# Attention's block mask moved from a product of its own into the free rows of the second rotary product

## The diff under test

The mask product is dropped. In its place the second rotary product (against `a_lo`) gets a query operand of its own, `second[h]`, and the rows in which `a_lo` was zero carry the mask: the query operand has a row of ones over the first 64 queries of a block, one row per block, and the key operand has -2^93 over the last 64 keys of that block in the same row. The mask rows are made once: VectorE clears three tiles at the start and writes 16 pieces of 32 x 64 later, GpSimd copies the key's rows into `a_lo` (two copies of 32 x 512). For every pair ScalarE copies the rounded rotary query into the own rows of `second[h]` with four activations of 32 x 512.

```diff
@@ -71,9 +71,8 @@
 KN = QR + SEQ
 VV = KN + 2 * SEQ
 PT = [VV + TOK * 2 * VDIM, VV + TOK * 2 * VDIM + TOK * PT_STEP + P]
-MASK_Q = PT[1] + TOK * PT_STEP + P
-MASK_K = MASK_Q + P
-MID_TILES = (MASK_K + P) // SEQ
+MASK_K = PT[0]
+MID_TILES = -(-(PT[1] + TOK * PT_STEP) // SEQ)
 CKV = (HEADS - KKV) * SEQ
 
 
@@ -97,7 +96,7 @@
 TAIL_HI_AT, TAIL_LO_AT = ([FORMS_AT + n * TILE_BYTES for n in at] for at in ((10, 14, 2, 6), (12, 0, 4, 8)))
 MIX_AT = INNER_AT + 2 * KD * TILE_BYTES
 CONV_AT = HEAD_OUT_AT = (INNER_AT, INNER_AT + KD * TILE_BYTES)
-SIN_AT, SQ_AT, SOFTMAX_AT = (INNER_AT + (2 * KD + i) * TILE_BYTES for i in range(3))
+SIN_AT, SQ_AT, *SECOND_AT, SOFTMAX_AT = (INNER_AT + (2 * KD + i) * TILE_BYTES for i in range(5))
 ARENA = INNER_AT + KF * TILE_BYTES
 PI_BELOW = 3.1415925
 ROUND = 1.5 * 2.0 ** 23
@@ -204,6 +203,7 @@
         tail_hi, tail_lo = ([placed(f"{n}{k}", at, 2 * SEQ) for k, at in enumerate(ats)]
                             for n, ats in (("tail_hi", TAIL_HI_AT), ("tail_lo", TAIL_LO_AT)))
         mix = placed("mix", MIX_AT, 6 * SEQ, F32)
+        second = [placed(f"second{h}", SECOND_AT[h], SEQ) for h in range(2)]
         sin, sq = placed("sin", SIN_AT, SEQ, F32), placed("sq", SQ_AT, SEQ, F32)
         raw = [sb(f"raw{s}", SLOT) for s in range(2)]
         split_slots = [sb(f"split{s}", 2 * SLOT + (PHASE, PLACE)[s] // 4, F32R) for s in range(2)]
@@ -261,6 +261,8 @@
             return vec[:, ds(m + VEC[name], 1)] if not isinstance(m, int) else vec[:, VEC[name] + m:VEC[name] + m + 1]
 
         SWAPPED = ((slice(0, ROPE), slice(ROPE, P)), (slice(ROPE, P), slice(0, ROPE)))
+
+        OWN, OTHER = ([[slice(half + g * HALF, half + (g + 1) * HALF) for half in (0, ROPE)] for g in order] for order in ((0, 1), (1, 0)))
 
         def tap(t, m):
 
@@ -301,7 +303,9 @@
         rms_done = sem("rms_done")
         silu_done = sem("silu_done")
         angles_ready, trig_done = sem("angles_ready"), sem("trig_done")
-        masks_made, ones_made, ident_made = sem("masks_made"), sem("ones_made"), sem("ident_made")
+        masks_cleared, query_mask, key_mask = sem("masks_cleared"), sem("query_mask"), sem("key_mask")
+        key_masked, second_ready = sem("key_masked"), sem("second_ready")
+        ones_made, ident_made = sem("ones_made"), sem("ident_made")
         keys_done = sem("keys_done")
         rope_ready = sem("rope_ready")
         scores_done = sem("scores_done")
@@ -427,6 +431,12 @@
                 do(pool.tensor_tensor(part[to, :], key[of, :], sin[of, :], ALU.mult))
             pool.tensor_tensor(turned_key, turned_key, part, ALU.add).then_inc(key_rotated, 1)
 
+            pool.wait_ge(key_mask, 2 * TOK)
+            for h in range(2):
+                pool.wait_ge(key_ready, h + 1)
+                rows = OTHER[h][0]
+                pool.tensor_copy(tile(a_lo, KQ + KKV + h)[rows, :], mid_lo[rows, MASK_K:MASK_K + SEQ]).then_inc(key_masked, 1)
+                pool.wait_ge(key_masked, h + 1)
             pool.wait_ge(rope_ready, 1)
             for m in range(2, KQ):
                 add_query_squares(m)
@@ -598,6 +608,7 @@
                 queries = [T.now("b4") - 1, T.now("b5") - 1]
                 keys = [T.now(f"b{b}") for b in K_BANKS]
                 pe.wait_ge(rope_ready, T.add("rope"))
+                pe.wait_ge(second_ready, T.add("second", 4))
                 for h in range(2):
                     pe.wait_ge(drained[Q_BANKS[h]], queries[h])
                     pe.wait_ge(drained[K_BANKS[h]], keys[h])
@@ -606,14 +617,12 @@
                         open_bank(qi)
                         o = bank[qi][:, 0:L]
                         qn = tuple(t[:, QN + h * SEQ + qi * P:QN + h * SEQ + (qi + 1) * P] for t in MID)
-                        qr = MID[h][:, QR + qi * P:QR + (qi + 1) * P]
+                        qr, second_qr = (t[:, qi * P:(qi + 1) * P] for t in (MID[h][:, QR:QR + SEQ], second[h]))
                         product(o, qn, tuple(t[:, KN + h * SEQ:KN + h * SEQ + L] for t in MID), True, False)
-
-                        for key in (tile(a_hi, KQ + KKV, L), tile(a_lo, KQ + KKV + h, L)):
-                            pe.matmul(o, qr, key, start=False, stop=False, skip_group_check=True)
-
-                        pe.matmul(bank[qi][:, L - P:L], mid_hi[:, MASK_Q:MASK_Q + P], mid_hi[:, MASK_K:MASK_K + P],
-                                  start=False, stop=True, skip_group_check=True).then_inc(scores_done, 1)
+                        pe.matmul(o, qr, tile(a_hi, KQ + KKV, L), start=False, stop=False, skip_group_check=True)
+
+                        pe.matmul(o, second_qr, tile(a_lo, KQ + KKV + h, L), start=False, stop=True,
+                                  skip_group_check=True).then_inc(scores_done, 1)
 
             def turn(h, tiles):
 
@@ -656,11 +665,11 @@
             pe.wait_ge(query_squares_added, KQ - 1)
             token_stat(7, acc)
             pe.wait_ge(key_ready, 2)
-            pe.wait_ge(masks_made, 1)
+            pe.wait_ge(key_masked, 2)
             pe.wait_ge(ident_made, 1)
 
 
-            with T.loop(pe, PAIRS - 1, slot0=1, slot1=1, rope=1, probs=8, **ROUND_USES):
+            with T.loop(pe, PAIRS - 1, slot0=1, slot1=1, rope=1, second=4, probs=8, **ROUND_USES):
                 values_taken = [(b, T.now(f"b{b}")) for b in V_BANKS]
                 scores()
                 pe.wait_ge(w_split[0], T.add("slot0"))
@@ -1045,10 +1054,17 @@
                 for h in range(2):
                     take(tile(MID[h][:, QR:], 0), tile(work, 5))
 
+            def second_queries():
+                for h in range(2):
+                    for rows in OWN[h]:
+                        act.activation(second[h][rows, :], tile(work, 5)[rows, :], ACT.Copy).then_inc(second_ready, 1)
+
             rotary_queries()
             queries(0)
             keys()
             split(0, UQ_N)
+            act.wait_ge(query_mask, 2 * TOK)
+            second_queries()
             values(1)
             act.wait_ge(drained[7], T.add("b7"))
             act.activation(token_rms[:, :], query_sum[:, :], ACT.Sqrt, bias=eps[:, 0:1], scale=1.0 / QRANK).then_inc(rms_done, 1)
@@ -1417,11 +1434,9 @@
 
             v.memset(eps[:, :], EPS)
             v.memset(ones[:, :], 1.0).then_inc(ones_made, 1)
-            mask_q, mask_k = (mid_hi[:, c:c + P].bitcast(F32) for c in (MASK_Q, MASK_K))
-            v.memset(mask_q[:, 0:P // 2], 1.0)
-            v.memset(mask_q[:, P // 2:P], 0.0)
-            v.memset(mask_k[:, 0:P // 2], 0.0)
-            v.memset(mask_k[:, P // 2:P], MASKED).then_inc(masks_made, 1)
+            mask_k = mid_lo[:, MASK_K:MASK_K + SEQ]
+            for t in (*second, mask_k):
+                v.memset(t[:, :].bitcast(F32), 0.0).then_inc(masks_cleared, 1)
 
 
             def first_split(i):
@@ -1486,6 +1501,14 @@
                 taken()
                 ready(lo(tile(LATENT[1], t), tile(work, KQ + t), tile(LATENT[0], t)))
             split(0, UQ_N)
+            v.wait_ge(masks_cleared, 3)
+            for h in range(2):
+                rows = OTHER[h][0]
+                for c in range(TOK):
+                    own_row = ident[rows, rows.start + c:rows.start + c + 1]
+                    queries_of, keys_of = (slice(c * P + half * ROPE, c * P + (half + 1) * ROPE) for half in range(2))
+                    v.tensor_scalar(second[h][rows, queries_of], ones[rows, 0:ROPE], own_row, None, ALU.mult).then_inc(query_mask, 1)
+                    v.tensor_scalar(mask_k[rows, keys_of], ones[rows, 0:ROPE], own_row, MASKED, ALU.mult, ALU.mult).then_inc(key_mask, 1)
             for m, b in enumerate(CQ_BANKS):
                 taken()
                 drain(b, v.scalar_tensor_tensor(tile(a_lo, m), bank[b][:, :], gain("mla_g_cq", m), tile(a_hi, m).bitcast(F32),
```

## What the kernel has to compute

```python
qn_b = q_n.reshape(bsz, nb, Q_BLOCK, h, QK_NOPE_DIM).transpose(1, 0, 2, 3, 4)
s = (jnp.einsum('bqhd,bkhd->bhqk', qn, k_n) + jnp.einsum('bqhd,bkd->bhqk', qr, k_r)) * scale
mask = k_chunk[None, :] <= q_chunk[:, None]               # chunks of 64
s = jnp.where(mask[None, None], s, jnp.float32(-1e30))
p = jax.nn.softmax(s, axis=-1).astype(v.dtype)
out = jnp.einsum('bhqk,bkhd->bqhd', p, v)
```

## Baseline

| | before |
|---|---|
| median of 3 runs | 1069.76 us |
| the profiled execution: its time, its span | 1069.4 us, 1067.6 us |
| TensorE clock granted over the span | 1.0 of full |
| PE busy | 1057.6 us (99%), 6714 products |
| PEld busy | 956.1 us (90%) |
| DVE busy | 806.5 us (76%), 1133 instructions |
| ACT busy | 507.1 us (48%), 720 instructions |
| POOL busy | 40.5 us (4%), 22 instructions |
| mask products, line 615 | 32, from 66.9 to 156.6 us, median 224 ns each |

### Its profile

One profiled execution on the slowest core, in us unless ns is written; L12 is line 12 of the kernel. 1 busy time (PEld: TensorE's weight loads), 2 busy tenths in 40 slices (PEclk: granted clock), 3 DMA queues, 4 the chain that ended last, 5 costly groups with the idle time before them and its releaser, 6 DMA issues.

```text
span 1067.6 us, 17579 instructions
## 1 busy us (share of the span) xinstructions
PE 1057.6 (99%) x6714; PEld 956.1 (90%) x6714; DVE 806.5 (76%) x1133; ACT 507.1 (48%) x720; POOL 40.5 (4%) x22
## 2 busy tenths in 40 slices
PE   9999999999999999999999999999999999999998
PEld 7788888889999999888888888888999999988887
DVE  5767774999999998734578677689999999873343
ACT  6586664745545555521353323365545554651221
POOL 0232221000000000000000000000000000000000
PEclk9999999999999999999999999999999999999999
DMA  7311121223233233233223232222333233222212
GB/s 270 116 63 40 56 79 45 114 99 103 113 118 115 82 117 108 80 108 108 93 95 107 91 115 83 91 107 80 118 118 112 87 115 118 97 91 108 99 40 80
DMA packets 16966, 106.21 MB, mean 99 GB/s; under 512 B 1888, under 2 KB 2272, under 8 KB 6432
## 3 DMA queue, kind: packets, MB, share of 16 engines
q1 hardware_dynamic: 16848, 105.43, 27.5%
q0 software_dynamic: 80, 0.26, 0.1%
HBM read 103.59 MB, written 2.10 MB: 99 GB/s over the span
## 4 chain that ended last, share of the span: by engine, by line
PE 91%; DVE 1%; ACT 1%; issue 1%; DVEq 0%
PE bank L466 30%; PE bank L468 29%; PE bank L467 29%; PE bank L613 1%; PE bank L627 1%; ACT split L1163 1%; DVE s_lo L1703 0%; PE bank L505 0%; PE bank L615 0%; PE bank L851 0%; PE bank L863 0%; DVE work L1692 0%; DVE raw L1690 0%; DVE sq L1397 0%; DVE work L1687 0%
## 5 line engine op out<-in xcount | busy, mean ns | idle before, releaser
L466 PE MATMUL bank<-x_hi,split 128*128 128x256 f32 (+1 forms) x704 | 204.4, 290 | 0.0
L467 PE MATMUL bank<-x_lo,split 128*128 128x256 f32 (+1 forms) x704 | 203.6, 289 | 0.0
L468 PE MATMUL bank<-x_hi,split 128*128 128x256 f32 (+1 forms) x704 | 203.6, 289 | 0.0
L897 ACT ACTIVATE split<-raw 128x2048 fp32r<-128x2048 f32 (+2 forms) x54 | 95.8, 1774 | 184.4 <-PE bank L468 180.4
L1347 DVE TENSOR_TENSOR split<-raw,split 128x2048 fp32r<-128x2048 f32 (+2 forms) x46 | 99.4, 2161 | 98.2 <-ACT split L897 98.1
L467 PE MATMUL bank<-inner_lo,split 128*128 128x512 f32 (+1 forms) x374 | 140.9, 377 | 0.0
L466 PE MATMUL bank<-inner_hi,split 128*128 128x512 f32 (+1 forms) x374 | 140.9, 377 | 0.0
L468 PE MATMUL bank<-inner_hi,split 128*128 128x512 f32 (+1 forms) x374 | 140.8, 376 | 0.0
L466 PE MATMUL bank<-x_hi,s_hi 128*128 128x256 f32 x480 | 134.4, 280 | 0.6 <-ACT work L1173 0.6
L467 PEld LDWEIGHTS bank<-x_lo,split 128*128 128x128 f32 x704 | 132.3, 188 | 3.0 <-issue 0.5
L466 PEld LDWEIGHTS bank<-x_hi,split 128*128 128x128 f32 x704 | 132.3, 188 | 3.0 <-issue 0.5
(11 more groups left out here) (240 smaller groups left out, 2087.3 us busy)
## 6 DMA issues: line engine op xcount, KB each, us to landing
raw<-weights_in SPq DMA_DIRECT2D x82, 1024.0 KB, 4.8
raw<-weights_in SPq DMA_DIRECT2D x12, 768.0 KB, 4.3
work<-x SPq DMA_DIRECT2D x4, 512.0 KB, 11.4
raw<-weights_in SPq DMA_DIRECT2D x4, 512.0 KB, 3.8
out<-head SPq DMA_DIRECT2D x3, 512.0 KB, 3.1
head<-head_in SPq DMA_DIRECT2D x1, 768.0 KB, 9.0
raw<-weights_in SPq DMA_DIRECT2D x3, 192.0 KB, 3.9
raw<-weights_in SPq DMA_DIRECT2D x1, 576.0 KB, 7.6
```

What stands on the lines that cost most here:

```text
L466: pe.matmul(o, lhs[0], rhs[0], start=start, stop=False, skip_group_check=True)
L467: pe.matmul(o, lhs[0], rhs[1], start=False, stop=False, skip_group_check=True)
L468: return pe.matmul(o, lhs[1], rhs[0], start=False, stop=stop, skip_group_check=True)
L897: act.activation(w_hi[s][:, 0:n], raw[s][:, 0:n], ACT.Copy).then_inc(hi_split[s], 1)
```

## A guess before measuring

In attention the prediction took TensorE's meeting with the ScalarE and VectorE chain, once per pair of heads, as deciding. Copies 1.2 us plus writes 0.2 less last pair 0.4 made 1.0 us slower: 1070.7 us, range 1068.6 to 1072.4.

## Measured

Run time went up by 0.77%.

The changed kernel takes 1077.77 us (median of 6 runs, 1073.75 to 1079.77) against 1069.2 us before (6 runs, 1068.32 to 1071.0): ratio 1.0077, 95% interval 1.0061 to 1.0093. It is 8.6 us slower. The forecast was 1070.7 us, with a range that ended at 1072.4.

What follows compares the result with a forecast made beforehand.

Steps and rivals of the forecast that it cites:

- the price of the sixteen writes: Before attention, ahead of the latents' rests: VectorE's sixteen small multiplications, 2.4 to 3 us, mostly in idle time, cost 0.2 us.
- The small term: The 0.2 us that VectorE's sixteen mask writes were to add ahead of the latents' rests, beyond 2.1 us of idle time.
- ScalarE's four copies ahead of the first pair: Between weight split and values: 2.2 us of copies find too little idle time, so values and every exponential come 1.2 us later.
- GpSimd's two copies: GpSimd's copies of the key's mask rows into a_lo: claimed to be hidden, at no cost.
- The looped pairs keep nothing of the removed products: Three looped pairs of attention: TensorE, come early, waits for ScalarE and VectorE, so none of the removed time survives there.
- The last pair gains 0.4 us: Last pair of attention: other products in between and over 2 us of slack there let it gain 0.4 us.
- The strongest way to the other side: Attention's turning point: the chain moves up with TensorE, the loop keeps its share of 3.5 us; near 1067.6 us.

## Looking back

### Why the prediction was wrong

The main cause of the 8.6 us: the change puts sixteen small mask writes of VectorE (32 x 64) between a weight split and the latents' rests that TensorE waits for, just where GpSimd rotates the key. Their sources lie in SBUF alone, and beside GpSimd's operations on SBUF five of the sixteen were held until GpSimd's current operation ended. The sixteen took 7.8 us instead of 2.7. TensorE stood idle for 6.0 us, its granted clock fell from 2.4 to 1.2 GHz, and the twelve products behind the wait took 5.3 us instead of 2.7.

Three runs show it, as ratios to the kernel before, where the change has 1.0077: with the writes in earlier idle time 1.0025; with a source in PSUM and all else alike 1.0012; with GpSimd made to wait for them 1.0055, the writes being 2.7 us there and the rest a late key and 3.4 us at half clock. Writes of another form, but from SBUF alone, stayed at 1.0094. The traces, read at the last turning of probabilities in attention, leave out what happens behind it. There, counted from the last product ahead of the first query, the change is 9.35 us later than before, the writes of another form 10.1, GpSimd made to wait 4.4, the PSUM source 1.9, the early writes 0.7.

This agrees with the Trainium skill, "SBUF — State Buffer", section "SBUF: two separate sides": VectorE and GpSimd share a pair of ports under an exclusive lock that an instruction keeps to its end, and VectorE asks for it when it runs in a two-port mode or, against a GpSimd instruction that reads SBUF, when it reads two inputs from SBUF. The trace agrees to 0.05 us in the ends of the held writes, and in the other direction as well: GpSimd's first addition takes 1.90 us where it starts inside VectorE's split and 1.28 us where it does not. In which mode the sixteen writes ran, no run here shows.

Sources in SBUF alone are not enough for a hold. The kernel before has both kinds in its trace. GpSimd is at one operation from 64.95 to 68.44 us, and at one from 92.47 to 97.09 us; the three lines of VectorE all read SBUF alone, and only the second, which reads two tensors, is longer than elsewhere:

```profile
67.87 0.17 DVE L1575 RECIPROCAL numbers<-numbers 128x4 f32<-128x4 f32 x1
68.07 0.40 DVE L1576 SCALAR_TENSOR_TENSOR numbers<-numbers 128x4 f32<-128x4 f32 x1
...
96.59 0.21 DVE L1534 TENSOR_SCALAR exp_bias<-row_max,numbers 128x1 f32<-128x1 f32 x1
```

The second, one case only, ends at 68.47 us, with GpSimd's operation, and takes 0.16 us in the kernel with the early writes, where GpSimd is idle at that moment. All 32 of the third kind take 0.21 us, beside GpSimd or not. So the trace of before already held a sign of the cost.

Point by point:

- **The step that failed: the price of the sixteen writes.** The forecast had 2.4 to 3 us for them, "mostly into 2.1 us of idle time: 0.2 us". The time without GpSimd was right (2.7 us when GpSimd was made to wait), but beside GpSimd they took 7.8 us, and the trace of before had GpSimd busy from 46.8 to 54.0 us in exactly that stretch. The cost behind the first query was 8.2 us by the trace, 6.0 of wait and 2.5 of half clock, less what that place cost before. That a wait also takes the clock down was not in the sum. The small term was somewhat low even without the hold: TensorE's wait for the rests, 0.2 us before, was 0.6 us with GpSimd made to wait and 1.1 us with the PSUM source.
- **ScalarE's four copies ahead of the first pair: 1.2 us forecast, right in size.** With the writes moved early, the first pair's turning of probabilities came 1.2 us later than before. The way there was partly another: the copies took 2.6 us, not 2.2, the values were taken 1.5 us later, and TensorE waited 1.06 us for the copies themselves ahead of the scores, which the forecast did not name. In the changed kernel TensorE waited 1.6 us for the copies and went about 3.4 us at 1.2 GHz after it. With the copies moved as well, the time was at 1.0009 of before (0.9998 to 1.002). In the loop the copies fit, as forecast: ScalarE's idle time ahead of the values fell from 2.8 us to 0.3 us. GpSimd's two copies caused no wait of TensorE.
- **The looped pairs keep nothing of the removed products: right.** TensorE's period per pair was 27.6 us before and 27.55 us after. With the mask products left out and nothing put in their place, it was 27.57 us, and the first pair's turning stood where it had stood before. In the changed kernel TensorE comes early to the turning of the third tile and waits 0.29 us there for VectorE's rest of the second tile, which follows ScalarE's gapless chain.
- **The last pair gains 0.4 us: right.** Its distance to the pair before shrank by 0.5 us in the changed kernel, and with the mask products left out and nothing put in their place attention ended 0.47 us early. That kernel was 1.5 us slower all the same (ratio 1.0014, 1.0005 to 1.0024), with a mixer's loop at its slower pace, so that no gain of the 3.5 us of mask products shows end to end.
- **The strongest way to the other side**, that the chain at the turning moves up with TensorE: it did not, beyond the 0.05 us per pair, in any of the traces.
- **What stays open: 1.7 us.** The loop of a channel mixer goes at 19.60 us or at 19.78 us for two turns, the same code in both cases, 1.7 to 1.8 us per loop. Of the eight profiles, those of the kernel before, of the writes in another form and of the PSUM source had both loops at the faster pace; the other five had one loop at the slower. This makes up the difference between the 8.4 us that the profiled execution of the change is behind at the end of attention and the 10.0 us by which its span is longer, and probably the 1.5 us of the kernel without mask products, whose profiled execution has a slow loop as well. It is also the likely reason why the early writes have a higher ratio than the PSUM source (1.0025 against 1.0012) though attention ends earlier with them. What picks the pace, and whether an earlier or later arrival does, was not tried.

### What to carry to other kernels

Before small VectorE work is put into a gap, look at what GpSimd does in that gap: a write of 32 x 64 from SBUF alone took 1.25 us there instead of 0.24 us, the rest of GpSimd's current operation, while operations on one column went through unharmed. Put such work where GpSimd idles or give it a source in PSUM, and look first for a similar operation beside GpSimd in the trace. Price a new wait of TensorE with the half clock that can follow it: 6.0 us of wait brought 2.5 us more here. And a product taken out of the busiest engine is worth only what the next meeting with another engine's chain lets through, here 0.5 of 3.5 us.

### What the runs showed that was not expected

- VectorE gets in once between two operations of GpSimd: the first two writes were held, and from the third on, up to 52.9 us, every second one was short (0.24 us), slipping in right behind the held one, and the next was held again (1.25 us).
- For these writes the hold depends on the source, not on which of the two forms was used: tensor_scalar and scalar_tensor_tensor from SBUF took 1.2 to 1.3 us beside GpSimd, tensor_scalar from PSUM 0.27 us. Operations on one column from SBUF (tensor_scalar 0.21 us, reciprocal 0.16 us) were not held.
- After TensorE's wait of 6.0 us the granted clock was 1.2 GHz for 6.8 us. After a wait of 1.06 us ahead of the first scores, with the writes early, it stayed at 2.4 GHz. After 1.48 us at the same place, with the PSUM source, a stretch at 1.2 GHz followed (mean 0.88 from 60 to 70 us). And after the same 1.06 us with GpSimd made to wait, 8 us behind a wait of 2.8 us, one followed too (mean 0.85 from 70 to 80 us). So the length of the last wait alone does not tell whether the clock falls.
- A copy of 32 x 512 on ScalarE takes 0.63 us, as long as one of 128 x 512 (0.61 us).
- The channel mixer's loop has two paces 1% apart, with no wait that the profile shows.
